# Separate semaphores for the first transfers of retention, convolution and gates, and the convolution's sample work moved behind its second tile

### Which function is being tuned?

```python
def causal_conv(x_new, buf, w):
    xx = jnp.concatenate([buf.astype(x_new.dtype), x_new], axis=1)
    y = lax.conv_general_dilated(xx, w[:, None, :], window_strides=(1,), padding='VALID', ...)
    return y, xx[:, xx.shape[1] - (CONV_W - 1):]

# ab_mixer
conv_out, conv_tail = causal_conv(qkv, conv_buf, conv_w)
gq, gk, gv = jnp.split(jax.nn.silu(conv_out), ...)
gq = l2_normalize(gq) * (GDN_DK ** -0.5)
gk = l2_normalize(gk)
beta = jax.nn.sigmoid(g_b)
g = -jnp.exp(a_log) * jax.nn.softplus(g_a + dt_bias)
o_g, s_new = gated_delta_chunked(gq, gk, gv, g, beta, s0, min(GDN_CHUNK, t))

# c_mixer (retention), after rotary on q and k
o, s_new = retention_chunked(q, k, v, s0, min(RET_CHUNK, t))
o = rms_norm(o, norm_g).reshape(b, t, RET_WIDTH) * jax.nn.silu(z)
return o @ w_out, s_new
```

### Which lines change?

The convolution's tap weights get a count of their own, which GpSimd and VectorE wait for; the samples' two transfers are issued behind the third large tile and are waited for by the samples' work alone, which VectorE does behind its second tile; ScalarE's sample activation and its square of tile 0 move there too. In the gates stage the rows that TensorE transposes have a count of their own, and VectorE waits for the two parameter rows just before it adds one of them. In retention the samples' values and the samples' gates have a count each.

```diff
--- before.py
+++ after.py
@@ -1737,8 +1737,8 @@
         tail = sb("conv_tail", [128, N, S, TAPS - 1])
         r, out = sb("l2_r", [128, 2, NT]), sb("l2_out", [128, OUTS, NT])
         x_in = [sem(f"x_in{g}") for g in range(N // GROUP)]
-        small_in, zeroed, diag_done, chain, conv_done, pe_conv_done, chain_s, tail_done = (
-            sem(n) for n in ("small_in", "zeroed", "diag", "chain", "conv", "pe_conv", "chain_s", "tail"))
+        w_in, small_in, zeroed, diag_done, chain, conv_done, pe_conv_done, chain_s, tail_done = (
+            sem(n) for n in ("w_in", "small_in", "zeroed", "diag", "chain", "conv", "pe_conv", "chain_s", "tail"))
         silu_done, silu_v_done, silu_s_done, sq_done, ss_done, log_done, r_done, y_done, v_stored, tail_stored = (
             sem(n) for n in ("silu", "silu_v", "silu_s", "sq", "ss", "log", "r", "y", "v_st", "tail_st"))
         stored = [sem(f"st{u}") for u in range(OUTS)]
@@ -1755,12 +1755,12 @@
 
         @block.sync
         def _(sp):
-            sp.dma_start(w[:, :, :], conv_w).then_inc(small_in, 16)
+            sp.dma_start(w[:, :, :], conv_w).then_inc(w_in, 16)
             for n, g in enumerate(order):
                 a = AB_QKV + GROUP * g
                 sp.dma_start(x[:, GROUP * g:GROUP * g + GROUP, TAPS - 1:TAPS - 1 + T],
                              ab[a:a + GROUP, :, 0:T].rearrange("t p n -> p t n")).then_inc(x_in[g], 16)
-                if n == 0:
+                if n == 2:
                     sp.dma_start(new[:, :, :], ab[AB_QKV:AB_QKV + N, :, T:NT].rearrange("t p n -> p t n")).then_inc(small_in, 16)
                     sp.dma_start(buf[:, :, :, :], conv_buf.rearrange("t p s j -> p t s j")).then_inc(small_in, 16)
             sp.wait_ge(tail_done, 1)
@@ -1779,7 +1779,7 @@
         @block.gpsimd
         def _(pool):
             pool.memset(x[:, :, 0:TAPS - 1], 0.0).then_inc(zeroed, 1)
-            pool.wait_ge(small_in, 48)
+            pool.wait_ge(w_in, 16)
             for i in range(GH):
                 for j in range(TAPS):
                     last = pool.tensor_tensor(diag[:, i, j, :], k.c("ident"),
@@ -1813,10 +1813,11 @@
         @block.vector
         def _(dve):
             dve.wait_ge(zeroed, 1)
-            dve.wait_ge(small_in, 48)
+            dve.wait_ge(w_in, 16)
 
             def samples():
 
+                dve.wait_ge(small_in, 32)
                 for j in range(TAPS):
                     src = buf[:, :, :, j] if j < TAPS - 1 else new[:, :, :]
                     ws = w[:, :, j:j + 1].broadcast_to((128, N, S))
@@ -1840,7 +1841,7 @@
                     dve.wait_ge(chain, (TAPS - 1) * t + j)
                     dve.scalar_tensor_tensor(a, x[:, t, j:j + T], w[:, t, j:j + 1], a, ALU.mult,
                                              ALU.add).then_inc(chain if j < TAPS - 1 else conv_done, 1)
-                if t == 0:
+                if t == 1:
                     samples()
             for t in range(NQK):
                 dve.wait_ge(r_done, t + 1)
@@ -1851,15 +1852,20 @@
 
         @block.scalar
         def _(act):
+            def square(t):
+                act.wait_ge(silu_done, t + 1)
+                act.activation(x[:, t, 0:NT], y[:, t, :], AF.Square).then_inc(sq_done, 1)
+
             for t in range(NQK):
                 act.wait_ge(conv_done, t + 1)
                 act.activation(y[:, t, 0:T], acc[:, t % 2, :], AF.Silu).then_inc(silu_done, 1)
-                if t == 0:
+                if t == 1:
                     act.wait_ge(chain_s, 2 * TAPS - 1)
                     act.activation(y[:, :, T:NT], acc_s[:, :, :], AF.Silu).then_inc(silu_s_done, 1)
                     act.wait_ge(silu_s_done, 1)
-                act.wait_ge(silu_done, t + 1)
-                act.activation(x[:, t, 0:NT], y[:, t, :], AF.Square).then_inc(sq_done, 1)
+                    square(0)
+                if t:
+                    square(t)
                 if t % 2:
                     i = t // 2
                     act.wait_ge(pe_conv_done, i + 1)
@@ -1920,10 +1926,10 @@
         eg_s = sb("eg_s", [S, GH])
         last_less = sb("last_less", [128, NG])
         sel = sb("sel", [S, 2, GH, S])
-        (loaded, zeroed, transposed, gt_done, x_done, clip_done, e_done, u_done, ru_done, rest_done, rest2_done,
+        (gates_in, loaded, zeroed, transposed, gt_done, x_done, clip_done, e_done, u_done, ru_done, rest_done, rest2_done,
          ln_done, log1p_done, sp_done, al_done, g_done, sums_done, row_done, row_copied, c0_done, c1_done, c2_done,
          c3_done, c1b_done, beta_done, eg_done, sel_done, sel_sum, gs_done) = (
-            sem(n) for n in ("loaded", "zeroed", "transposed", "gt", "x", "clip", "e", "u", "ru", "rest", "rest2",
+            sem(n) for n in ("gates_in", "loaded", "zeroed", "transposed", "gt", "x", "clip", "e", "u", "ru", "rest", "rest2",
                              "ln", "log1p", "sp", "al", "g", "sums", "row", "row_copied", "c0", "c1", "c2", "c3",
                              "c1b", "beta", "eg", "sel", "sel_sum", "gs"))
         block = ctx.enter_context(nc.Block())
@@ -1932,7 +1938,7 @@
 
         @block.sync
         def _(sp):
-            sp.dma_start(raw[:, :], ab[AB_GATES][0:8, :]).then_inc(loaded, 16)
+            sp.dma_start(raw[:, :], ab[AB_GATES][0:8, :]).then_inc(gates_in, 16)
             sp.dma_start(al[:, :], a_log.broadcast_to((128, GH))).then_inc(loaded, 16)
             sp.dma_start(db[:, :], dt_bias.broadcast_to((128, GH))).then_inc(loaded, 16)
 
@@ -1942,7 +1948,7 @@
 
         @block.tensor
         def _(pe):
-            pe.wait_ge(loaded, 48)
+            pe.wait_ge(gates_in, 16)
             for t in range(NTT):
                 n = min(128, NT - 128 * t)
                 last = pe.transpose(ps[0:n, 0, 8 * t:8 * t + 8], raw[:, 128 * t:128 * t + n], k.c("ident")[0:8, 0:8])
@@ -1969,6 +1975,7 @@
             dve.tensor_copy(gt[:, 0:NCK, :], ps[:, 0, 0:8 * NCK].rearrange("p (t h) -> p t h", h=8)).then_inc(gt_done, 1)
             dve.tensor_copy(gt[0:S, NCK, :], ps[0:S, 0, 8 * NCK:8 * NCK + 8]).then_inc(gt_done, 1)
             dve.wait_ge(gt_done, 2)
+            dve.wait_ge(loaded, 32)
             dve.tensor_tensor(x[:, :, :], gt[:, :, 0:GH], rows(db), ALU.add).then_inc(x_done, 1)
             dve.wait_ge(x_done, 1)
             dve.tensor_scalar(e[:, :, :], x[:, :, :], CLIP, None, ALU.min).then_inc(clip_done, 1)
@@ -2006,7 +2013,7 @@
 
         @block.scalar
         def _(act):
-            act.wait_ge(loaded, 48)
+            act.wait_ge(loaded, 32)
             act.activation(al[:, :], al[:, :], AF.Exp).then_inc(al_done, 1)
             act.wait_ge(clip_done, 1)
             act.activation(e[:, :, :], e[:, :, :], AF.Exp).then_inc(e_done, 1)
@@ -2933,7 +2940,7 @@
         qz = sb("rs_q_blocks", [128, 2, 2, S, 32])
         old = sb("rs_old", [128, NSL, 2, 512])
         new = sb("rs_new", [128, 2, 2, 512])
-        c_in, small_in, p_stored = sem("c_in"), sem("small_in"), sem("p_stored")
+        c_in, vs_in, gate_s_in, p_stored = sem("c_in"), sem("vs_in"), sem("gate_s_in"), sem("p_stored")
         v_in, gate_in, old_in = ([sem(f"{n}{u}") for u in range(m)] for n, m in (("v_in", NV), ("gate_in", NG), ("old", NSL)))
         out_stored, new_stored = ([sem(f"{n}{u}") for u in range(2)] for n in ("out_st", "new_st"))
         i_done, in_done, kt_done, kz_done, vt_done, v_done, qx_done, o_done, ds_done, s_done = (
@@ -3000,7 +3007,7 @@
                              out[:, i % 2, :, 0:width(item)]).then_inc(out_stored[i % 2], 16)
 
             values(0)
-            sp.dma_start(vs[:, :, :, :], cc[C_V:C_V + 4 * RH, :, T:NT].rearrange("(h t) p n -> p h t n", h=RH)).then_inc(small_in, 16)
+            sp.dma_start(vs[:, :, :, :], cc[C_V:C_V + 4 * RH, :, T:NT].rearrange("(h t) p n -> p h t n", h=RH)).then_inc(vs_in, 16)
             sp.dma_start(rc[:, :, :], ret_const.rearrange("h p n -> p h n")).then_inc(c_in, 16)
             state(0)
             values(1)
@@ -3009,7 +3016,7 @@
             gates(1)
             values(2)
             sp.dma_start(gate_s[:, :, :, :], cc[C_Z:C_Z + 4 * RH, :, T:NT].rearrange("(h t) p n -> p h t n", h=RH)
-                         ).then_inc(small_in, 16)
+                         ).then_inc(gate_s_in, 16)
             for g in range(G):
                 if g + NV < G:
                     values(g + NV)
@@ -3037,7 +3044,7 @@
         @block.tensor
         def _(pe):
             def sample_values():
-                pe.wait_ge(small_in, 32)
+                pe.wait_ge(vs_in, 16)
                 for h in range(RH):
                     for d in range(DV):
                         last = pe.matmul(ps[32 * h:32 * h + S, 7, 128 * d:128 * d + 128], vs[:, h, d, :], k.c("ident"), start=True,
@@ -3376,7 +3383,7 @@
                 if item[0] == "o":
                     pool.wait_ge(gate_in[item[1] % NG], 16 * (item[1] // NG + 1))
                 else:
-                    pool.wait_ge(small_in, 32)
+                    pool.wait_ge(gate_s_in, 16)
```

### What did one profiled run look like?

One profiled execution on the slowest core, in us unless ns is written; L12 is line 12 of the kernel. 1 busy time (PEld: TensorE's weight loads), 2 busy tenths in 40 slices (PEclk: granted clock), 3 DMA queues, 4 the chain that ended last, 5 costly groups with the idle time before them and its releaser, 6 DMA issues. The chain is left out here.

```text
span 3110.1 us, 46098 instructions
## 1 busy us (share of the span) xinstructions
PE 2768.4 (89%) x17223; PEld 2427.4 (78%) x17223; DVE 1510.1 (49%) x2284; ACT 920.2 (30%) x1619; POOL 700.6 (23%) x640
## 2 busy tenths in 40 slices
PE   7999999777876888889888999999979998999888
PEld 7998888543433787789857999999966778999668
DVE  5366777687455676344143512111117874250533
ACT  5311111465765101133133310001114443231331
POOL 0001222275560222122002213000006632220020
PEclk9999999898987899889999999999989998999999
DMA  7477999766432410241463122222238883313551
GB/s 266 140 251 280 346 330 335 233 198 202 131 105 101 132 41 19 89 129 66 153 230 123 62 96 106 95 84 102 88 119 263 269 275 131 100 53 125 204 169 62
DMA packets 277470, 489.89 MB, mean 158 GB/s; under 512 B 42425, under 2 KB 147514, under 8 KB 276930
## 3 DMA queue, kind: packets, MB, share of 16 engines
q1 hardware_dynamic: 257986, 420.66, 40.5%
q0 software_dynamic: 15120, 51.46, 4.8%
q10 hardware_dynamic: 4176, 15.32, 1.2%
HBM read 378.83 MB, written 112.78 MB: 158 GB/s over the span
## 5 line engine op out<-in xcount | busy, mean ns | idle before, releaser
L604 PE MATMUL ps<-in_hi,w_halves 128*128 128x344 f32 x1536 | 499.1, 325 | 42.1 <-DVE in_lo L543 35.3
L606 PE MATMUL ps<-in_hi,w_halves 128*128 128x344 f32 x1536 | 494.3, 322 | 0.0
L605 PE MATMUL ps<-in_lo,w_halves 128*128 128x344 f32 x1536 | 493.8, 321 | 0.0
L604 PEld LDWEIGHTS ps<-in_hi,w_halves 128*128 128x128 f32 x1536 | 292.5, 190 | 45.6 <-DVE in_lo L543 36.0
L411 POOL TENSOR_TENSOR w_halves<-w_raw,w_halves 128x1024 fp32r<-128x1024 f32 x60 | 147.2, 2455 | 738.1 <-ACT w_halves L473 738.1
L307 PE MATMUL ps<-in_hi,w_halves 128*128 128x344 f32 x960 | 307.8, 321 | 4.9 <-DVE w_halves L272 4.9
L308 PE MATMUL ps<-in_lo,w_halves 128*128 128x344 f32 x960 | 307.2, 320 | 0.0
L309 PE MATMUL ps<-in_hi,w_halves 128*128 128x344 f32 x960 | 307.1, 320 | 0.0
L605 PEld LDWEIGHTS ps<-in_lo,w_halves 128*128 128x128 f32 x1536 | 291.9, 190 | 1.1
L606 PEld LDWEIGHTS ps<-in_hi,w_halves 128*128 128x128 f32 x1536 | 292.0, 190 | 0.0
L1664 PE MATMUL ps<-in_hi,wv_hi 128*128 128x344 f32 x696 | 228.6, 328 | 2.0 <-DVE wv_lo L1512 2.0
(11 more groups left out here) (379 smaller groups left out, 5721.7 us busy)
## 6 DMA issues: line engine op xcount, KB each, us to landing
k_pages<-in_cache_k SPq DMA_DIRECT2D x256, 256.0 KB, 4.5
v_pages<-in_cache_v POOLq DMA_DIRECT2D x160, 256.0 KB, 5.2
v_pages<-in_cache_v SPq DMA_DIRECT2D x96, 256.0 KB, 3.0
w_raw<-in_w_c SPq DMA_DIRECT2D x48, 512.0 KB, 4.3
in_raw<-og SPq DMA_DIRECT2D x120, 172.0 KB, 3.5
cc<-stage SPq DMA_DIRECT2D x40, 516.0 KB, 2.7
kq_raw<-in_w_mem SPq DMA_DIRECT2D x32, 512.0 KB, 3.9
w_words<-in_mem_k SPq DMA_DIRECT2D x16, 1024.0 KB, 6.0
```

What stands on the lines that cost most here:

```text
L604: pe.matmul(acc(n), w_hi[:, t, a:b], h, start=(kt == 0), stop=False)
L605: pe.matmul(acc(n), w_hi[:, t, a:b], l, start=False, stop=False)
L606: last = pe.matmul(acc(n), w_lo[:, t, a:b], h, start=False, stop=(kt == KT - 1))
```

### How long did it take before?

| | |
|---|---|
| median of 3 runs (lowest to highest) | 3111.43 us (3108.52 to 3114.39) |
| profiled execution, its own time | 3111.76 us |
| its span in the profile | 3110.1 us |
| TensorE matmul, busy | 2768.4 us (89% of the span) |
| VectorE, busy | 1510.1 us (49%) |
| ScalarE, busy | 920.2 us (30%) |
| GpSimd, busy | 700.6 us (23%) |
| mean granted TensorE clock, share of full | 0.946 |

### What happened to the run time?

The edit hardly moved the run time (-0.41%).

The changed kernel takes 3098.52 us (median of 6 executions, 3096.32 to 3103.41) against 3112.91 us for the kernel before, executed beside it. The ratio is 0.9959 with a 95% interval of 0.9947 to 0.9972: a gain of 12.8 us of 3112.91, between 8.7 and 16.5. The profiled execution took 3098.11 us.

What follows compares the result with a forecast made beforehand. Nothing was taken as throughput-bound where the change acts: engines idle at three stage starts until the last transfer sharing a count lands. Retention 7.2, convolution 1.9 and gates 0.8 sum to 9.9 us, so 3101.5 us, range 3097 to 3108.

Steps and rivals of the forecast that it cites:

- the shift goes through to the end of retention: Retention: few waits inside the loop are for transfers, so the earlier start should reach the stage's end, 7.2 us.
- The term of 7.2 us: Retention: with its own count the matmul group starts 7.4 us earlier, and the loop moves by almost all, 7.2 us.
- The convolution's term: Convolution: VectorE, released by the sample buffer at 916.68, could start near 914.8; the start moves the end, 1.9 us.
- the samples' work only changes place: Convolution: VectorE runs without a gap from its start, so moving the samples' work was given no gain of its own.
- The gates' term: Gates stage: transposes of 1.04 us waited for the third transfer and now run while the small rows land, 0.8 us.
- The feared stall on the samples: Convolution: samples' pieces behind three large tiles land late (15.4 us); VectorE stalls 3 us before its third tile.

### Why was the prediction right, and which of its terms were mis-sized?

- **The main cause is retention's wait for a transfer that it did not need.** One count held the samples' values and the samples' gates, so TensorE's 32 matmuls on the values waited for the gates, 15.2 us into the stage, though the values had landed at 7.8. With a count of its own they start 7.7 us into the stage, 7.5 us sooner, and the stage fell from 278.5 to 269.6 us in the whole change. That edit alone made the kernel 7.2 us faster (95% interval 3.1 to 11.2), against 12.8 us (8.7 to 16.5) for the whole change. In five profiles without the edit, and without added matmuls in retention, the stage took 277.1 to 279.7 us; in the two with it 269.6 and 272.2.
- **The step "the shift goes through to the end of retention" held.** The first sample state was stored 8.1 us sooner, and no later transfer ate the gain: the waits for transfers inside the loop came to 9.2 us, against 10.2 before. The term of 7.2 us lies between what the stage lost with that edit alone (6.3 us, with two stretches of the turns at 0.98 and 0.95 of full clock) and in the whole change (8.9 us). About half a us beyond the wait came from TensorE's clock, which the prediction left out: the four matmuls of the first state change took 3.41 us at a mean granted clock of 0.55, and now take 2.88 us at 0.65. A further 0.8 us came inside the loop and is not traced. With matmuls of no use that kept TensorE busy through the old wait, the clock rose early, yet the 32 matmuls began no sooner and the stage fell by 1.9 us only. So the clock is an addition, the wait the cause.
- The Trainium skill's page "DMA: Bandwidth & Descriptors", section "Rules for kernel authors", says "Dedicate one sem" on the semaphore of a DMA. The traces show what that was worth here: a semaphore of its own for one transfer let the reader of that transfer start 7.5 us sooner.
- **The convolution's term was mis-sized: 1.9 us forecast, 2.7 us in the profile (74.0 us against 76.7).** The prediction counted only VectorE's earlier start. That start came 1.2 us sooner in the whole change, 1.6 with the convolution's part alone and 1.8 with the taps' own count alone, where the samples' transfers still follow the first large tile. So three large tiles issued in a row may delay the first one: the quickest of the six landed 5.7 and 5.3 us after issue in the first two kernels, 5.1 in the third; that the other tiles cause it is not shown. Most of the rest came from a step of the prediction that failed, "the samples' work only changes place". GpSimd started sooner on the taps and VectorE came later to the samples, so GpSimd was done first, and VectorE's small additions on the samples then took 257 ns, where beside a working GpSimd they took 339. Their chain shrank from 3.3 to 2.3 us. With the own count alone, and nothing moved, the stage took 74.2 us, so in these profiles moving the transfers and the samples is worth 0.2 to 0.4 us.
- The Trainium skill's page "GPSIMD Engine Reference", section "Specifications", says that GpSimd shares its SBUF interfaces with VectorE and that VectorE instructions with two SBUF inputs contend for them. The trace agrees for small operations: the same addition of two tiles of 128x96 in SBUF took 339 ns beside GpSimd's work and 257 ns after it. It shows next to nothing for the large sums of 128x1024, which also read two tiles in SBUF: three took 3.98 us beside GpSimd and 3.92 after it.
- **The gates' term was a little small: 0.8 us forecast; VectorE reached the parameter row 1.35 us sooner in the whole change and 0.9 us sooner with that part alone.** Transposes and copies now run while the last small transfer is still on its way, and its landing ends VectorE's wait. As a time of the kernel it can't be told from nothing: that part alone gave 0.9992 of the time, between 0.9976 and 1.0008.
- **The feared stall on the samples did not come.** Their buffer, now issued behind three large tiles, landed 9.3 us after issue, 3.2 us before VectorE came to it. With the convolution's part alone it took 11.7 us and 1.1 us were left, so the margin is small.
- **The sum was right within what the runs can tell.** In the profiles the three stages give 8.9 + 2.7 + 1.35 = 13.0 us, against 9.9 forecast and 12.8 (8.7 to 16.5) measured. Of the 3.1 us between 9.9 and 13.0, retention gives 1.7, the convolution 0.8 and the gates 0.55. With each part alone the profiles give 6.3 + 2.9 + 0.9 = 10.1 us, and the measured interval holds both sums. That 13.0 comes so near to 12.8 is in part luck. The time of 3098.52 us lies in the range of 3097 to 3108, near its lower end.
- **What stays open in the sum.** The remaining 1.4 us of the gates stage and the 3.4 us of the untouched states stage (the delta rule's, two stages behind the gates) need no edit of their code: a kernel with the code of before in both had 17.9 us in the gates stage, not 19.3, and 87.1 us in the states stage, not 94.6. The prediction had no term for such shifts. In the profile of the whole change the stages from the convolution up to the linear one lost 8.5 us, only about 4 of them where the edits act, while the code ahead of the convolution took 3.7 us more. So how much of the 12.8 us comes from a favourable clock is open.

### What carries over to other kernels?

At the start of each stage, look at the releaser in the row of an engine's first work: where it is a transfer that the instruction does not read, one count holds too much, and the gap between the landing of what it reads and its start is a first estimate of the price. It is worth most where the whole rest of the stage hangs on that first group, and little where a second engine or a second transfer lands just behind. Check also what the other streams behind the same count do when they start sooner: here GpSimd finished early enough to leave VectorE alone.

### What did the runs show of the hardware that was not expected?

The same code of the delta rule's states stage, which follows the gates stage and the inverse, took 94.2 to 94.6 us in five profiles, 91.2 in one and 87.1 in two, at mean granted clocks of 0.79 to 0.80, 0.83 and 0.87. The profiles do not scatter, they fall into groups. In steps of 3 us the granted clock of the five long ones takes the same course within 0.02, and so does that of the two short ones. The groups part ahead of that stage: in the gates stage TensorE's clock rose to 2.4 GHz for the last time 5.3 to 5.5 us before the inverse's first transfer in the five, and 6.75 to 6.9 us before it in the three others, and from there on through the inverse the courses differ. No one edit decides it: the stage was short with the gates' edit alone and with the convolution's own count alone, and long with the convolution's whole part. Matmuls of no use at the start of the gates stage raised the clock early, but it fell again, rose for the last time 5.4 us before the inverse, and the states stage was long. This is an order found in eight profiles, one of each kernel, and not a cause that a run has tested; what sets the moment of that rise stays open. A stage that an edit does not touch can so differ by 7 us between two kernels, more than most terms of this prediction.
